# The mixer's input matrix with rows 4p to 4p+3 in partition p: a change of layout in a transformer block on eight cores

**Profiler page.** One profiled execution on the slowest core, in us unless ns is written; L12 is line 12 of the kernel. 1 busy time (PEld: TensorE's weight loads), 2 busy tenths in 40 slices (PEclk: granted clock), 3 DMA queues, 4 the chain that ended last, 5 costly groups with the idle time before them and its releaser, 6 DMA issues.

```text
span 889.5 us, 6314 instructions; the slowest of 8 cores (884.9 to 889.5 us)
## 1 busy us (share of the span) xinstructions
PE 666.9 (75%) x2729; PEld 250.4 (28%) x2729; DVE 216.7 (24%) x231; ACT 102.4 (12%) x161; POOL 35.2 (4%) x37
## 2 busy tenths in 40 slices
PE   0567569999999668877796977777876776667765
PEld 0132114434466212234242422222322222122111
DVE  0011104556877767244033100000000001000001
ACT  0633008001000111231031000001000001000000
POOL 4000001100800000000000000000000000000000
PEclk9776868999988858999988898999999799998999
DMA  9999999999999999999999999999999999999995
GB/s 275 324 346 344 349 335 328 342 340 326 340 344 345 327 342 341 321 345 337 340 337 338 339 344 348 339 346 343 345 344 347 335 342 346 346 345 340 307 343 199
DMA packets 35164, 297.14 MB, mean 334 GB/s; under 512 B 3948, under 2 KB 4664, under 8 KB 10048
## 3 DMA queue, kind: packets, MB, share of 16 engines
q1 hardware_dynamic: 34128, 296.27, 97.8%
q10 hardware_dynamic: 496, 0.43, 0.2%
q0 software_dynamic: 512, 0.05, 0.1%
HBM read 296.20 MB, written 0.52 MB: 334 GB/s over the span
## 4 chain that ended last, share of the span: by engine, by line
DMA 80%; PE 12%; DVE 5%; SPq 1%; ACT 1%; issue 1%; another core or an unknown queue 0%; DVEq 0%; ACTq 0%
DMA stage<-in_w_ada 20%; DMA broad<-in_w_up 16%; DMA broad<-in_w_gate 8%; DMA stage<-in_w_in 8%; DMA wide<-in_w_ada 6%; DMA stage<-in_w_down 6%; DMA broad<-in_w_down 6%; DMA broad<-in_w_out 6%; PE PS L1459 5%; DMA xtok<-in_ctx 5%; PE PS L1149 3%; DVE acc L878 2%; PE PS L1171 1%; DVE acc_first L878 1%; SPq L540 1%; PE PS L1280 1%
## 5 line engine op out<-in xcount | busy, mean ns | idle before, releaser
L1459 PE MATMUL PS<-broad,h 128*64 128x512 f32 x704 | 192.5, 660 | 61.3 <-DMA broad<-in_w_up 35.7
L1219 PE MATMUL PS<-stage,xT 128*128 128x512 f32 x320 | 145.3, 614 | 1.7 <-ACT rawB L629 1.7
L1459 PEld LDWEIGHTS PS<-broad,h 128*64 128x64 f32 x704 | 59.8, 149 | 191.0 <-issue 95.8
L1219 PEld LDWEIGHTS PS<-stage,xT 128*128 128x128 f32 x320 | 62.4, 197 | 82.3 <-issue 78.7
L878 DVE SCALAR_TENSOR_TENSOR acc<-stage,sil,acc 128x2048 f32<-128x2048 f32 x30 | 70.8, 2361 | 37.7 <-DMA stage<-in_w_ada 37.5
L1171 PE MATMUL PS<-wide,silp 128*32 128x512 f32 x256 | 47.2, 875 | 40.7 <-DMA wide<-in_w_ada 39.8
L1108 DVE COPY both<-PS 128x512 f32<-128x512 f32 (+1 forms) x6 | 3.8, 682 | 256.1 <-PE PS L1459 256.1
L1149 PE MATMUL PS<-broad,hid 128*64 128x512 f32 x192 | 48.7, 656 | 20.7 <-DMA broad<-in_w_down 19.2
L1149 PE MATMUL PS<-stage,hid 128*64 128x512 f32 x144 | 34.6, 603 | 17.4 <-DMA stage<-in_w_down 17.4
L1257 PE MATMUL PS<-stage,own 128*32 128x512 f32 (+1 forms) x256 | 30.7, 597 | 13.9 <-DMA stage<-in_w_in 13.7
L878 DVE SCALAR_TENSOR_TENSOR acc_first<-stage,sil,acc_first 128x2048 f32<-128x2048 f32 x15 | 36.7, 2447 | 10.8 <-DMA stage<-in_w_ada 10.6
(11 more groups left out here) (196 smaller groups left out, 386.3 us busy)
## 6 DMA issues: line engine op xcount, KB each, us to landing
stage<-in_w_ada SPq DMA_DIRECT2D x64, 1024.0 KB, 19.4
wide<-in_w_ada SPq DMA_DIRECT2D x16, 2048.0 KB, 28.8
stage<-in_w_in SPq DMA_DIRECT2D x32, 1024.0 KB, 26.8
broad<-in_w_gate SPq DMA_DIRECT2D x16, 2048.0 KB, 32.5
broad<-in_w_up SPq DMA_DIRECT2D x16, 2048.0 KB, 36.2
broad<-in_w_down SPq DMA_DIRECT2D x12, 2048.0 KB, 32.3
stage<-in_w_down SPq DMA_DIRECT2D x18, 1024.0 KB, 13.2
broad<-in_w_out SPq DMA_DIRECT2D x8, 2048.0 KB, 26.1
```

The source lines that it names most:

```text
L1219: last = mm(PS[:, bank, :], xT[:, k, P * t:P * t + P], columns(k), start=(k == 0), stop=(k == KC - 1))
L1459: last = mm(PS[half_rows(q % 2), q // 2, :], h2[:, k, :], w[:, c:c + BANK], start=(k == 0), stop=(k == KC - 1))
```

**Timings so far.**

| what | value |
|---|---|
| median of the timed runs | 890.56 us |
| profiled execution, slowest core | 891.25 us, span 889.5 us |
| spans of the 8 cores | 884.9 to 889.5 us |
| busy share of TensorE, VectorE, ScalarE, GpSimd | 75%, 24%, 12%, 4% |
| moved by DMA | 297.14 MB in 35164 packets, mean 334 GB/s |
| packets under 512 B / under 8 KB | 3948 / 10048 |
| chain that ended last | DMA 80%, PE 12%, DVE 5% |
| first long piece of that chain | load of the context rows, 6.75 to 51.7 us |
| transposes of x on TensorE | 96, 16.0 us busy in all |

**Computes.**

```python
mod = (silu(c) @ w_ada + b_ada)          # six blocks of 2048: sh1, sc1, gt1, sh2, sc2, gt2
mod_c = silu(c_ctx) @ w_ada + b_ada
h = rms_norm(x, g_mix_pre) * (1 + sc1) + sh1
hc = rms_norm(xc, g_mix_pre) * (1 + csc1) + csh1
p = h @ w_in                             # keys and values 0:1024, queries 1024:2560, convolution 2560:4096
pc = hc @ w_in[:, :1024]                 # the context needs keys and values alone
...                                      # norms, rotary, two attentions, gated short convolution
y = concatenate([oa, ob, oc]) @ w_out
x = x + gt1 * rms_norm(y, g_mix_post)
h2 = rms_norm(x, g_ffn_pre) * (1 + sc2) + sh2
x = x + gt2 * rms_norm((silu(h2 @ w_gate) * (h2 @ w_up)) @ w_down, g_ffn_post)
```

**Change tried.** In w_in, each block of 512 rows is now spread so that partition p holds rows 4p to 4p+3, and chunk 4j+i takes row i of the four. x and the two adaLN rows are turned from columns 4 apart to match. The two b_ada blocks and g_mix_pre, which came as rows and were turned on TensorE, are now loaded straight into that order as columns, four elements a run; the rows tile keeps its b_ada load, whose turned columns for these two blocks are no longer read.

```diff
-        colB = small("colB", [P, 28])
+        colB = small("colB", [P, 12])
+        colM = small("colM", [P, 3, KC])
...
-        g_mix_pre = colB[:, 0:16]
+        g_mix_pre = colM[:, 2, :]
...
-        v_in = a["w_in"].rearrange("(k p) n -> p k n", p=P)
+        v_in = a["w_in"].rearrange("(j p i) n -> p j i n", p=P, i=4)
...
-        N_CONST = 5 + 2 + 2 + 1 + 2 * A_TILES
+        N_CONST = 7 + 2 + 2 + 1 + 2 * A_TILES
...
-                    load(to[:, :].rearrange("p (k n) -> p k n", k=2), v_in[:, 2 * u:2 * u + 2, 0:2 * BANK])
+                    load(to[:, :].rearrange("p (k n) -> p k n", k=2), v_in[:, u // 2, 2 * (u % 2):2 * (u % 2) + 2, 0:2 * BANK])
...
-                    load(to[:, :].rearrange("p (i n) -> p i n", i=2), v_in[:, 2 * q:2 * q + 2, 2 * BANK:4 * BANK])
+                    load(to[:, :].rearrange("p (i n) -> p i n", i=2), v_in[:, q // 2, 2 * (q % 2):2 * (q % 2) + 2, 2 * BANK:4 * BANK])
...
-                    load(to[:, :], v_in[:, u - U_C, 4 * BANK:8 * BANK])
+                    j, i = divmod(u - U_C, 4)
+                    load(to[:, :], v_in[:, j, i, 4 * BANK:8 * BANK])
...
-            ld(rows[0:16, 1, :], a["g_mix_pre"].rearrange("(r n) -> r n", n=P))
-            ld(rows[16:28, 1, :], a["conv_w"].rearrange("t (c n) -> (t c) n", n=P))
+            ld(rows[0:12, 1, :], a["conv_w"].rearrange("t (c n) -> (t c) n", n=P))
+            for n, vec in enumerate((a["b_ada"][0:D], a["b_ada"][D:2 * D], a["g_mix_pre"])):
+                ld(colM[:, n, :].rearrange("p (j i) -> p j i", i=4), vec.rearrange("(j p i) -> p j i", p=P, i=4))
...
-                    bias = by_row(colA[:, KC * b:KC * b + KC])
+                    bias = by_row(colM[:, b, :])
...
-            nc.vector.tensor_copy(colB[:], PS[:, 7, P:P + 28]).then_inc(cols_ready, 1)
+            nc.vector.tensor_copy(colB[:], PS[:, 7, P:P + 12]).then_inc(cols_ready, 1)
...
-                    n = P * (4 * c + i)
-                    last = nc.tensor.transpose(PS[:, 4 + g % 2, P * i:P * i + P], xtok[:, t, n:n + P], ident[:])
+                    n = 4 * P * c
+                    last = nc.tensor.transpose(PS[:, 4 + g % 2, P * i:P * i + P], xtok[:, t, n + i:n + 4 * P:4], ident[:])
...
-                nc.tensor.transpose(PS[:, 7, P:P + 28], rows[0:28, 1, :], ident[0:28, 0:28]).then_inc(rows_turned, 1)
+                nc.tensor.transpose(PS[:, 7, P:P + 12], rows[0:12, 1, :], ident[0:12, 0:12]).then_inc(rows_turned, 1)
...
-                    last = nc.tensor.transpose(PS[:, 6 + b, P * c:P * c + P], row[:, b, P * c:P * c + P], ident[:])
+                    last = nc.tensor.transpose(PS[:, 6 + b, P * c:P * c + P], row[:, b, c:4 * P:4], ident[:])
```

More of the change, by code:

```diff
@@ L361, in hybrid_block @@
         assert at[0] <= SBUF_END, at[0]
-        g_mix_pre = colB[:, 0:16]
+        g_mix_pre = colM[:, 2, :]
         b_ffn, g_ffn_pre = colF[:, 0:2, :].rearrange("p b k -> p (b k)"), colF[:, 2, :]
         def tap(t, c):
-            return colB[:, 16 + 4 * t + c:17 + 4 * t + c]
+            return colB[:, 4 * t + c:4 * t + c + 1]
         def far_chunk(t, k):
```

**Forecast.** The prediction took the kernel to be bound by its weight loads. It added 3 us for small loads to 890.6 us, giving 893.6, and forecast 893.0 us as part falls into the start; range 887.5 to 899.0 us.

**Effect.** The kernel needs nearly the same time, 0.45% more.

The changed kernel takes 895.0 us in the median of 6 runs (893.65 to 896.93), where the kernel before takes 891.07 us in 6 runs. The ratio is 1.0045, with a 95% interval of 1.0034 to 1.0056. The spans of the profiled execution's eight cores have a mean of 889.2 us, against 886.9 us before. Runs in which half the chip ran slower at a lower granted clock are left out of every ratio.

A forecast was written before the change was run, and what follows sets the result against it.

The forecast's parts named there:

- the small loads: Loads of two b_ada blocks and g_mix_pre: 1,536 packets at 30 ns, about 3 us of all sixteen engines added.
- I book nothing for them: The 32 w_in loads keep bytes and runs, only partition distance grows from 16 to 64 KB: no cost.
- The rival named for the other side: Neighbouring rows raise w_in's 335 to 340 GB/s to 345, 2 to 3 us less, 888.8 us; faster by over 0.2%: 0.25.
- The turns: Strided reads in 96 transposes of x (16.0 us in all) or 8 adaLN rows stay off the path unless growing several times.
- The small vectors: b_ada blocks and g_mix_pre must land before TensorE's fifth adaLN unit; earlier ones landed 11.3 us after issue, no stall expected.
- The claim that the DMA engines are never idle: DMA engines 99 to 100% busy from 50 to 800 us: added packets push every later load back, nothing gives it back.

**Why the prediction had the direction and not the cause.**

**The outcome.** The forecast was 893.0 us, slower by 0.27%, within 887.5 to 899.0 us; the kernel took 895.0 us, 0.45% more than before. Direction and range held. The sum behind them did not: it gave the whole 3 us to the small loads and nothing to w_in. That the total came near is luck, since one term was about three times too large and the one left out was about as large as the whole forecast.

**The main cause: w_in's new row order in its 4 KB loads.** With only the 16 loads of keys, values and queries in the new order, and everything else as before, the kernel took 904.04 us against 901.57 us, a ratio of 1.0034 (1.0016 to 1.0051); the whole change had 1.0031 (1.0020 to 1.0043) on the same chip. The mean span of the eight cores grew by 2.2 us with those 16 loads alone and by 1.6 us with the whole change. On the chip of the other parts it grew by 1.8 us with all of w_in in the new order and nothing else changed, and fell by 0.1 us with everything changed but w_in. The 4,096 packets a core of these loads take 211 to 213 ns in the mean in kernels with the whole change or with these loads alone, 208 ns with w_in's order alone, and 191 to 194 ns in every kernel with the old order. At 21 ns each that is 5.4 us of sixteen engines, more than the kernel lost. So the order as the cause is shown by the runs, and the way from the longer packets to the loss is not.

**The step that failed: "I book nothing for them".** With these words the prediction put the w_in loads at nothing. It saw that the 32 loads of w_in keep their bytes and the length of their pieces, and that only the distance between partitions grows from 16 to 64 KB, and it concluded that they cost the same. But the order in which a load walks through memory had changed as well. Before, the two pieces of a partition in one 4 KB load lay 2 MB apart and the next partition's pieces 16 KB further; now the two pieces lie 16 KB apart and the next partition starts 64 KB further. The 8 KB loads, one piece a partition, went from 16 to 64 KB in the same way, and adding them to the change brought nothing more (1.0034 without them, 1.0031 with them and the rest). In the packets' records too, 8 KB packets between 350 and 410 us, where these loads are, took 384 ns in the mean with the whole change and 387 ns with the 4 KB loads alone in the new order, on the same chip. So 64 KB between partitions is not costly by itself in loads of one 8 KB piece a partition. Which part of the walk is costly, the neighbouring pairs or the pairs together with the 64 KB, and what in the memory makes it so, was not separated.

The Trainium skill, in "DMA: Bandwidth & Descriptors", section "Latency and other measured facts", lists DMA rates that fall as the distance between partitions grows in large powers of two, from 512 KiB up. No load here has such a distance between partitions, and the 8 KB loads at 64 KB show no loss.

**The rival named for the other side was the right place with the wrong sign.** It said that neighbouring rows in a partition's loads could raise w_in's rate to w_gate's 345 GB/s and bring the kernel to 888.8 us. In the 4 KB loads the new order made it worse. The gain it named was also a little large: 33.5 MB at 340 or 335 GB/s instead of 345 GB/s are 1.4 to 2.9 us, not 2 to 3 us.

**The term that was mis-sized: the small loads.** The prediction counted 1,536 packets at 30 ns for the two b_ada blocks and g_mix_pre, 3 us of all sixteen engines. The trace has 64 more packets than before, since the 16 B pieces of a load are recorded as 16 packets of 512 B with 16 of 4 B. The small queue's packets took 15.8 us more of engine time (26.7 against 10.9 us), which is 1.0 us of sixteen engines. With the small loads alone the kernel took 901.49 us against 900.97 us, a ratio of 1.0009 (0.9997 to 1.0020), and the mean span of the cores did not move. With them issued five times it took 906.17 us, a ratio of 1.0047 (1.0035 to 1.0059), so about 0.28 us each, which gives an estimate of 0.8 us for the three. Beside w_in's new order even that is not seen.

**What held.** The turns stayed off the path: their weight loads grew from 141 to 212 ns, and with the turns alone, where they took 198 ns, the ratio was 0.9994 (0.9980 to 1.0008). The small vectors landed 10.7 to 11.6 us after their issue in the first microseconds, long before TensorE's fifth adaLN unit, which began after 50 us. The claim that the DMA engines are never idle, so that nothing is given back, held only in part. In the first comparison the sum of the packets' time stayed at 872 us, as the 8 KB packets took 4.8 us of sixteen engines less while the 4 KB ones took 5.4 us more, and the DMA engines stood idle for 17.2 us a core instead of 15.0 us. Of the 2.2 us of growth, 1.2 us lie between 180 and 210 us and 0.4 us between 20 and 60 us. The first stretch of idle time comes with w_in's new order alone and with the small loads alone, the second with the small loads alone: there the loads wait for TensorE to free a slot. How the longer 4 KB packets and the idle time hang together is not shown.

**What to carry to other kernels.**

Where loads bound a kernel, a layout change that keeps bytes and piece length is still not free: compare the addresses that one load visits one after another, partition by partition, and look at the mean time of the packets by size, which pointed at the cause in one number (192 to 213 ns) while the median landing stayed at 26.8 us. Test the parts on one chip, since the chips differed by 10 us and the effect was 3 us. Look at the mean span of all cores beside the slowest one: w_in's order alone moved the former by 1.8 us and the median of the latter by 0.1 us. Count small loads by the packets that the trace records, and multiply a suspected small cost, as with the fivefold loads here, rather than try to see 0.1% directly.

**What the runs showed of the hardware that was not expected.**

When one of two neighbouring cores moves less, the other can move more. Cores 2 and 3 from 30 to 40 us and from 190 to 200 us, first before and then after:

```profile
30.00:40.00 10.00, 2.81 (x13) 0.60 (x16) 2.08 (x6) 6.74 (x6) 0.00 (x0) 0.61 1.00 351
...
190.00:200.00 10.00, 9.58 (x26) 3.54 (x25) 7.91 (x4) 0.37 (x1) 0.00 (x0) 1.00 1.02 350
...
30.00:40.00 10.00, 3.15 (x12) 0.55 (x4) 2.08 (x6) 4.58 (x5) 0.00 (x0) 0.74 1.00 333
...
190.00:200.00 10.00, 10.00 (x25) 4.50 (x24) 9.04 (x4) 0.00 (x0) 0.00 (x0) 1.00 0.98 338
```

```profile
30.00:40.00 10.00, 1.05 (x3) 0.13 (x1) 2.08 (x6) 4.27 (x5) 0.00 (x0) 0.63 0.94 319
...
190.00:200.00 10.00, 10.00 (x24) 4.50 (x25) 8.14 (x4) 0.00 (x0) 0.00 (x0) 1.00 0.76 274
...
30.00:40.00 10.00, 4.08 (x20) 0.92 (x19) 2.08 (x6) 7.30 (x6) 0.00 (x0) 0.66 1.00 364
...
190.00:200.00 10.00, 9.09 (x25) 3.33 (x23) 9.21 (x5) 0.87 (x2) 0.00 (x0) 1.00 0.99 366
```

From 30 to 40 us the two cores together move 684 GB/s before and 683 GB/s after, but split 351 and 333 before and 319 and 364 after. From 190 to 200 us the DMA engines of core 2 are idle for a quarter of the time, at 274 GB/s, and core 3 runs at 366 GB/s instead of 338, which makes up for part of it: the sum falls from 688 to 640 GB/s. In this execution all four even cores lag and all four odd ones lead, with spans of 891.2 to 893.2 us against 885.2 to 887.9 us. The metric is the slowest core, so a loss that falls on one core of a pair can count for more than its mean: in these two executions 2.3 us in the mean span and 3.7 us in the slowest. It need not; with w_in's order alone the slowest core grew less than the mean.

The Trainium skill, "HBM Reference", section "Specifications (TRN2)", says that the two cores of a domain share its bandwidth of about 716 GB/s. The sums of cores 2 and 3 here, 640 to 688 GB/s, agree with it in that they stay below this figure and that one core gains when the other moves less; that these two cores are such a pair is taken from that, no run tests it.

TensorE reading its weights from columns 4 apart takes 198 to 212 ns where contiguous columns take 141 ns, and with that alone changed the kernel took no longer.
